# Eleven early output units moved from the attention stage into the late merge

## What was changed

Five of the 16 early output units stay in the attention stage. The other eleven are taken from it and put into the late merge, one behind each of its first eleven quadruples, with their order, buffers and arithmetic as they were; their PSUM banks there come from the rotation over all eight. The rate at which filler goes between attention's steps is worked out from the number of filler units, so it falls from 76 to 65 units over the same 44 places.

```diff
+FINS_EARLY = 5
...
+    fins = [(c, jb) for jb in range(8) for c in range(EARLY)]
+
     def early_parts():
         for jb in range(8):
             for c in range(EARLY):
...
         for c in range(EARLY):
             for w in range(2):
                 yield "br1", (7, c, w)
-        for jb in range(8):
-            for c in range(EARLY):
-                yield "fin", (c, jb)
+        for a in fins[:FINS_EARLY]:
+            yield "fin", a
...
+    fins = fins[FINS_EARLY:]
     for jb in range(8):
         for c in range(EARLY, NCH):
             merge(jb, c)
+            if fins:
+                a = fins.pop(0)
+                step("fin", *a, banks=[bk.rot(0, 8)], blocks=[("wo", a[1], 0)])
     for c in range(EARLY, NCH):
         final(c)
```

## The computation

```python
def merge(x, attn_o, ag, pool_o, pg, ma, mp, w_attn_br, w_pool_br, w_out):
    a = (attn_o * jax.nn.silu(ag)) @ w_attn_br
    p = (pool_o * jax.nn.silu(pg)) @ w_pool_br
    return x + (jax.nn.sigmoid(ma) * a + jax.nn.sigmoid(mp) * p) @ w_out
```

## The kernel as it stood

| what | value |
|---|---|
| time, median of 3 runs | 742.37 us (738.9 to 742.82) |
| the profiled execution's own time | 742.84 us |
| its span on the slowest core (core 5) | 741.3 us |
| TensorE (PE) matmul busy | 666.0 us, 90% |
| ScalarE (ACT) busy | 337.9 us, 46% |
| VectorE (DVE) busy | 296.9 us, 40% |
| GpSimd (POOL) busy | 171.3 us, 23% |
| mean granted TensorE clock of core 5 | 0.972 of full |

### Profiler output for the unedited kernel

The page is one execution under the profiler, slowest core; times in us unless marked ns, Lnnn a source line. Parts: engine busy times, 40 slices in busy tenths (PEclk is TensorE's granted clock), DMA queues, the critical chain, the costliest instruction groups (busy, mean ns, idle before and its releaser), DMA issues.

```text
span 741.3 us, 12247 instructions; the slowest of 8 cores (730.9 to 741.3 us)
## 1 busy us (share of the span) xinstructions
PE 666.0 (90%) x3868; PEld 349.8 (47%) x3868; DVE 296.9 (40%) x466; ACT 337.9 (46%) x596; POOL 171.3 (23%) x233
## 2 busy tenths in 40 slices
PE   4778787999999999986777999999986999999998
PEld 2444444555555555542322444444443555555554
DVE  2465543330003355445778344544642211221243
ACT  4376744883333333356776775767531111111100
POOL 3000001000007867230010123222310332233310
PEclk9999978999999999998999999999998999999999
DMA  8968847112120213130012343544587455443373
GB/s 202 243 185 100 118 113 118 30 29 43 30 43 15 41 18 58 15 57 1 1 22 75 58 72 57 73 73 71 87 191 206 97 122 136 105 104 57 58 184 149
DMA packets 36270, 64.08 MB, mean 86 GB/s; under 512 B 3665, under 2 KB 18193, under 8 KB 36210
## 3 DMA queue, kind: packets, MB, share of 16 engines
q0 software_dynamic: 17552, 31.27, 27.6%
q1 hardware_dynamic: 18656, 32.05, 16.1%
q10 hardware_dynamic: 2, 0.00, 0.0%
HBM read 82.39 MB, written 12.64 MB: 128 GB/s over the span
## 4 chain that ended last, share of the span: by engine, by line
PE 66%; ACT 10%; issue 8%; DMA 7%; POOL 4%; DVE 4%; ACTq 0%; SPq 0%; DVEq 0%; POOLq 0%
PE psum L965 56%; DMA ring<-wts 3%; ACT ga L699 2%; PE psum L1044 2%; ACT arena L729 2%; PE psum L1070 2%; PE psum L1074 2%; PE psum L1021 2%; ACT ga L674 2%; DMA yT<-xrx 1%; ACT ga L701 1%; PE psum L1060 1%; DMA yT<-pw_sb 1%; POOL arena L634 1%; POOL arena L638 1%
## 5 line engine op out<-in xcount | busy, mean ns | idle before, releaser
L965 PE MATMUL psum<-hT,ring 128*128 128x416 bf16 x2000 | 382.3, 346 | 13.4 <-DVE hT L810 5.0
L965 PEld LDWEIGHTS psum<-hT,ring 128*128 128x128 bf16 x2000 | 195.0, 99 | 178.8 <-issue 35.8
L585 POOL DMA_DIRECT2D ring<-wts x116 | 63.3, 548 | 321.1 <-PE psum L965 308.4
L729 ACT ACTIVATE arena<-psum 128x1024 bf16<-128x1024 f32 (+1 forms) x70 | 65.2, 932 | 27.9 <-PE psum L1044 25.6
L788 ACT ACTIVATE arena<-psum 128x416 bf16<-128x416 f32 x48 | 24.8, 517 | 111.7 <-PE psum L965 111.6
L933 DVE SCALAR_TENSOR_TENSOR arena<-arena,psum 128x416 f32<-128x416 bf16 x48 | 28.2, 588 | 105.1 <-PE psum L965 105.1
L863 DVE TENSOR_TENSOR arena<-arena 128x1024 bf16<-128x1024 bf16 (+1 forms) x70 | 46.3, 666 | 53.3 <-ACT arena L729 38.9
L965 PE MATMUL psum<-ga,ring 128*128 128x416 bf16 x320 | 64.3, 345 | 0.0
L965 PE MATMUL psum<-gp,ring 128*128 128x416 bf16 x320 | 63.0, 340 | 0.0
L965 PE MATMUL psum<-qm,ring 128*128 128x416 bf16 x320 | 58.1, 339 | 4.3 <-DVE xrx L947 1.9
L891 DVE TENSOR_TENSOR arena<-arena 128x860 f32<-128x860 f32 (+1 forms) x20 | 21.4, 1072 | 74.0 <-ACT arena L753 67.4
(11 more groups left out here) (84 smaller groups left out, 632.8 us busy)
## 6 DMA issues: line engine op xcount, KB each, us to landing
ring<-wts POOLq DMA_DIRECT2D x116, 256.0 KB, 4.7
gp<-x SPq DMA_DIRECT2D x16, 512.0 KB, 14.1
yT<-arena SPq DMA_DIRECT2D x28, 208.0 KB, 1.9
arena<-xT SPq DMA_DIRECT2D x6, 832.0 KB, 4.3
scr<-ga SPq DMA_DIRECT2D x1, 3072.0 KB, 33.6
arena<-scr SPq DMA_DIRECT2D x4, 512.0 KB, 7.8
pw_sb<-xT SPq DMA_DIRECT2D x6, 208.0 KB, 4.5
xrx<-xT SPq DMA_DIRECT2D x6, 208.0 KB, 4.4
```

Source lines behind the costliest of these rows:

```text
L585: e.dma_start(out=ring[:, i % RING, :], in_=wts[STORED.index((typ, j))]).then_inc(w_in[i % RING], 16)
L729: e.activation(out=praw[0:nk, n % 2, :, 0:4 * nq], in_=pb01[0:nk, :, 0:4 * nq], func=AF.Exp, scale=0.125).then_inc(sc_gone, 1)
L965: ins = e.matmul(pb[b][:, 0:CH], lhsT=wb[:, kc, :], rhs=src[:, kc, cols(c)], start=(kc == 0), stop=(kc == 7))
```

## Forecast, written ahead of the run

The prediction took the kernel to be bound by TensorE, busy 90% of the span. Removing the 10.3 us hole less 3.3 us given back in attention made 7.0 us, so 735.4 us, between 731.5 and 740.0.

## Measured

Change in run time: -1.1%.

The kernel with the change takes 732.87 us (median of 4 runs, 731.2 to 733.19), the kernel before 741.18 us in four runs beside it (738.9 to 742.82). The ratio is 0.9885, with a 95% interval of 0.9851 to 0.9919: 8.5 us faster, by 6.0 to 11.0 us.

The account below looks back on a forecast made before the run.

Parts of the forecast that it names:

- The waits behind attention: Behind the last attention item, TensorE waits for five residual buffers: 7.7 us of idle time, all of which should go.
- waits for weight blocks: In the merge, the weight ring gets a little tighter; counted as nothing.
- The clock behind the last wait: Lower granted clock after TensorE's last wait: 1.0 us before 570 and 1.6 us behind it.
- the hole: Behind the last attention item, TensorE's waits plus the lower clock: 10.3 us, which should go wholly.
- Attention gives back 3.3 us at eight places: In attention with less filler, score matmuls wait for ScalarE's instruction pair: eight places at about 0.4 us.
- ScalarE's share: ScalarE's busy share over about 150 us of attention, to rise from 0.75 to about 0.85.
- A lap of five buffers: Output units' residual loop, store and load about 5 us each; moved units some 7 us apart give it about 35 us.
- The other side: ScalarE's latency paces attention: 13 us of new waits, 745 us; no chance of its own, slower overall 0.06.
- the term of attention: New TensorE idle time in attention from thinner filler, 3.3 us, taken off the gain.

## Afterwards

### Why the prediction was right, and where its sizes were off

The main cause. Before the change sixteen output units followed one another closely and needed sixteen residuals through five buffers, each of which is stored and loaded again. VectorE's adds, one for each unit, came 2.75 us apart, where PE needs 1.41 us for a unit and the adds come 1.71 to 1.88 us apart in a run where PE never waits for them (that with fewer weight loads, below). Once the PSUM banks were full PE waited: 7.4 us on a core in the mean. With one unit every 7.04 us the loop keeps up and these waits are gone. That this, and not the move out of attention, is the gain was shown from both sides. With the eleven units taken out of attention just the same but put back to back, the kernel took 741.5 us, as before. With the units left in attention and nine buffers instead of five it took 731.4 us, as with the change (732.9 us).

- *The waits behind attention cost 7.7 us and go wholly.* Right. It was read on the slowest core; the mean of eight is 7.4 us, and with the change no such wait is left. 0.6 us of waits for weight blocks came in the merge, up to 2.7 us on one core; the prediction counted this as nothing.
- *The clock behind the last wait costs 2.6 us more, 10.3 us in all.* Right, with some luck. With all sixteen units on one weight block, which leaves out seven weight loads, no wait was left and PE's last stretch took 175.9 us on every core; before it took 186.1 us in the mean. So the hole cost 10.2 us, 2.8 us more than its waits. At most 2.3 us of that is the clock: this is what the shares below 1.00 add up to in the windows of 5 us from 545 to 585 us, mean of eight. The rest, about 0.5 us, no run here explains. The luck is that the prediction read one core. On that core the hole was 11.4 us, and reading it about 1 us too short gave nearly the mean.
- *Attention gives back 3.3 us at eight places.* The mechanism was right, and this is the term that was mis-sized. The waits stand where they were forecast, behind the pair of long instructions on ScalarE, but at three of the eight places and not at all: 0.38, 0.94 and 0.94 us, where before there were two, of 0.94 and 0.25 us. That is 1.1 us of new idle time, the same on every core, instead of 3.3. As a whole the stage got 14.4 us shorter where the eleven units are worth 15.5 us. What was off is ScalarE's share, which was to rise from 0.75 to about 0.85. The work was as fixed as it was taken to be: from the first branch unit to the last attention item ScalarE was busy 85.0 us before and 84.0 us with the change, while the stretch went from 131.2 to 116.2 us. But its mean share was 0.65 and not 0.75, which was read in one stretch of 20 us, and it rose to 0.72. And the rise did not fall on the crowded part. Before, the output units stood at the end of attention, in its last 21 us, with ScalarE busy 0.37 of the time, and ahead of them it was busy 0.70. With them gone the other filler, and the ScalarE work that belongs to it, spreads over all of the stretch at 0.72.
- *A lap of five buffers takes a store and a load of about 5 us each.* The mechanism was right but its account incomplete, in two ways. First, SyncE's queue walks its list in order and had no more than two stores under way; with the wait moved one store back the adds came 2.4 to 2.6 us apart, the waits fell from 7.4 to 4.7 us and the kernel gained 2.5 us (by its interval 1.1 to 3.9 us), so about a third of the waits was order and not buffers. Second, the 5 us are no constant: in the run with seven weight loads left out, stores and loads took 3.0 to 3.9 us on the slowest core (medians), all waits went, and the kernel took 732.2 us. Neither changes the forecast, as the change takes the load off the loop whatever sets its pace.
- *The other side, 745 us, by attention paced by ScalarE's latency.* It did not come: attention got shorter by 14.4 us, where the eleven units are worth 15.5 us.

The forecast was 7.0 us and the measured gain is 8.5 us (8.3 us by the landmarks). Over all cores it is made of the hole of 10.2 us, less 0.8 us that PE loses behind attention with the change (most of it the waits for weight blocks), less 1.1 us in attention. So two errors stand against each other: the term of attention was 2.2 us too large, and the 0.8 us in the merge were counted as nothing.

On the shared engines the Trainium skill has a rule, in "DMA: Bandwidth & Descriptors", section "Issuing engines are not separate DMA queues": transfers that different engines issue run on the same sixteen DMA engines and interleave. The trace agrees as far as it goes: on the slowest core of the kernel before, GpSimd's weight loads had 44.4% of the sixteen engines and SyncE's stores and loads 37.1%, and leaving out most of the first there brought a store from 4.2 to 5.8 us down to 3.0 to 3.8 us.

### What to carry to other kernels

When a unit of work needs a buffer that must go out and come back, compare the distance of the units with the whole loop (store, the wait in the queue that issues it, load, evict) divided by the buffers, and not with the engine's own time. Look also at how many stores the issuing queue lets be under way. If the units come faster in a burst, the cure can be to spread them where other work lies between, or to have more buffers; here the one gave 8.5 us and the other 10.7 us, with intervals that overlap (8.3 and 8.6 us by the landmarks of all cores), and the scratch of the stage that had just ended was room enough. When units are taken out of filler, ask where in the stage they stood and what the other engines did there: here they stood where ScalarE was busy 0.37 of the time, and the rest of the filler spread out, so the busiest part hardly got busier (0.70 to 0.72).

### What the runs showed of the hardware

A store of 208 KB had no fixed latency: in medians of a group on the slowest core it took 3.0 to 3.8 us with few weight loads beside it, 4.2 to 5.8 us with them, and 6.4 to 6.9 us in the run with nine buffers.

An idle time of PE that ended on VectorE could cost more than itself. On seven of eight cores of the kernel before, waits were followed by stretches at the lower of the two clock levels, in which eight matmuls took 2.93 us instead of 1.57 us. It did not follow every wait: core 0 idled 9.4 us behind attention, the most of all, and its clock stayed at 1.00 in every window there, while core 7 with 6.1 us had windows at 0.68 and 0.70. Nor did the length of the single wait decide: on core 3 the clock was lower right after one of 2.3 us (0.84 from 550 to 555 us), on core 2 it stayed at 1.00 behind one of 3.3 us (555 to 560 us). What decides between them these runs don't show.
